# Query tiles of a chunk-causal attention stage in groups of eight key blocks, differential heads first, and the last stage's loads issued from the expert stage

## The chip, the cores and the metric

The kernel runs on one core of one Trainium2 chip. The metric is the device time of one execution in microseconds, the median of several runs. All data is float32.

## What is computed

One encoder block over 1024 tokens of 1024 features: a modulated RMS norm, one input projection, two kinds of attention heads side by side, one output projection with a gated residual, a second norm, a top-4-of-32 router, 32 experts with a clamped SwiGLU, and a final norm.

```python
# 8 latent (MLA) heads, q and k 96 wide, v 64 wide:
p = softmax(mask(q k^T * 96**-0.5));  o = p v
# 4 differential heads, two score matrices each, v 128 wide:
w = softmax(mask(q1 k1^T)) - lam * softmax(mask(q2 k2^T));  o = w v
o_diff = rms_norm(o_diff, g_subln) * (1 - lambda_init)
x = x + gt1 * (concat(o_mla, o_diff) @ w_out)
h = rms_norm(x, g_norm2) * (1 + sc2) + sh2
x = x + gt2 * moe_ffn(h);  out = rms_norm(x, g_final)
# mask: a query reads the keys of its own chunk of 64 and of all earlier chunks
```

With tiles of 128 queries and blocks of 128 keys, query tile i reads i+1 key blocks: 36 (tile, block) pairs in all for each head.

## The kernel before, in words

The program is a row of blocks, each with one instruction stream for each engine and a barrier behind it: tables and modulation; a loop over the eight token tiles for the projections; the attention stage; the experts; the final norm. The change touches the last three.

**Attention.** `attention_plan()` writes one list of steps which TensorE, ScalarE and VectorE all walk, each doing its part of a step, so that the list is the program order of all three; semaphores join them. The units are (query tile i, head u), with u 0 to 7 the MLA heads and 8 to 11 the differential heads. A unit has one or two items, an item being one score matrix of 128 queries by 128(i+1) keys: 16 items a tile, 128 in all. The steps are:

- S, for an item: TensorE makes the scores (L873 for MLA heads, L878 for the halves of a differential head, which lie on rows 0 to 63 and 64 to 127 of the array), VectorE writes the mask (L1019) and takes the negated maximum (L1022), ScalarE takes exp with the row sum (L958). `scores_of` has four PSUM banks: items up to four key blocks wide go round four slots, wider ones round two.
- W, for a differential head: VectorE mixes the two exp matrices (L1030 to L1034).
- T: TensorE transposes the weights block by block (L890), four to a PSUM bank, and VectorE (L1048) and ScalarE (L969) by turns copy a bank out.
- PV, one unit behind: TensorE multiplies by the values (L901, L904), VectorE scales the result out (L1057).
- The tail of tile i-1 lies in the units of tile i, at the places that the table `tail` gives: sq and headnorm (L1064 to L1070, with a power by GpSimd in between), oT (transposes L847), mix0 and mix1 (output projection by halves L918, L1094 and L1096 behind them), norm (L1105), xT, router (L928), rank and slots. The last tile's tail stands behind everything.

SyncE loads the next tile's queries and stores each tile's x_acc and x_hat; GpSimd scatters the table of routed rows (L828).

**Experts.** 17 experts with up to 184 rows run `one_pass`, then 14 and those that a count read at run time adds run `narrow_pass` with at most 128 rows. In a narrow pass TensorE does 4 x 8 matmuls for gate and up (L1368), transposes the activation in four pieces (`turn_act`, L1359), which ScalarE copies out (`take_act`, L1452), and does 2 x 8 matmuls for the way down (L1388). GpSimd gathers rows, scatters results into x_acc and reads the row lists (L1242).

**Final norm.** Behind the barrier SyncE loads the gain and the eight tiles of x_acc (L1581, L1583), ScalarE takes sums of squares (L1601), VectorE the means (L1607), GpSimd the power (L1593), VectorE scales (L1615), SyncE stores (L1586).

## Time and profile before

| what | us |
|---|---|
| median of 3 runs (lowest to highest) | 2566.0 (2561.34 to 2571.85) |
| the profiled execution's own time | 2564.23 |
| its span | 2562.2 |
| attention: first score matmul to last head's result | 416.6 to 881.0 |
| last tile's tail | 881.0 to 924 |
| experts: first gathered rows turned to last scatter issued | 948 to 2524 |
| final norm: first DMA to end | 2536.9 to 2562.2 |

Times inside the program are counted from the start of the span. The profiled execution lies 1.8 us below the median of the three runs. A float32 matmul is shown as two matmul records with a weight load each, a transpose as one. Matmul records are pipelined and overlap, so a busy share near 100% does not say that TensorE is at its peak; the distance from one record to the next does.

### The profile page before, as it was taken

The numbers are of one execution on the slowest core, as the hardware profiler recorded it, in microseconds if no ns is written. First come the engines' busy times: TensorE is split into PE (matmuls) and PEld (weight loads), VectorE is DVE, ScalarE is ACT, GpSimd is POOL, SyncE is SP. The second block draws the span as 40 slices with busy tenths as digits, with TensorE's granted clock in tenths as the row PEclk, the third lists the DMA queues.
The fourth block names the chain that finished last, engine by engine and source line by source line (L and its number), as shares of the span: only waits on it lengthen the run. The fifth ranks groups of instructions, "written<-read, shape, count | busy, mean of one in ns | idle before, by whom it ended". The sixth has DMA issues, their size and how long they took to land. (4 is left out here: it accounts for less than half of the span.)

```text
span 2562.2 us, 32964 instructions
## 1 busy us (share of the span) xinstructions
PE 2395.8 (94%) x12248; PEld 1721.5 (67%) x12248; DVE 939.4 (37%) x2591; ACT 481.7 (19%) x1237; POOL 224.6 (9%) x268
## 2 busy tenths in 40 slices
PE   5999998988999859999999999999999999999993
PEld 2555555556666539999999999999944444444441
DVE  2555555566666522222222222222222222222222
ACT  1121213233333211111111111111111111111112
POOL 0000000000000010010011010111010101010001
PEclk9999997899999969999999999999999999999996
DMA  9222223111100058677777788878899999999984
GB/s 342 78 71 84 70 85 120 35 63 44 36 17 19 26 195 289 224 251 253 252 253 261 249 269 273 287 265 291 295 332 350 343 348 351 350 345 348 349 286 147
DMA packets 276421, 547.54 MB, mean 214 GB/s; under 512 B 11518, under 2 KB 45908, under 8 KB 274364
## 3 DMA queue, kind: packets, MB, share of 16 engines
q1 hardware_dynamic: 263180, 508.05, 56.0%
q0 software_dynamic: 13104, 37.64, 6.1%
q8 instruction: 89, 1.46, 0.2%
q14 instruction: 48, 0.39, 0.0%
HBM read 506.48 MB, written 39.17 MB: 213 GB/s over the span
## 5 line engine op out<-in xcount | busy, mean ns | idle before, releaser
L1327 PE MATMUL scores<-arena 128*128 128x136 f32 (+10 forms) x4352 | 574.8, 293 | 0.0
L1327 PEld LDWEIGHTS scores<-arena 128*128 128x128 f32 x4352 | 571.4, 196 | 0.0
L1368 PE MATMUL scores<-arena 128*128 128x512 f32 x960 | 420.5, 591 | 0.0
L1368 PEld LDWEIGHTS scores<-arena 128*128 128x128 f32 x960 | 179.1, 189 | 215.9 <-issue 215.9
L1345 PE MATMUL bank<-arena 128*128 128x136 f32 (+10 forms) x2176 | 291.4, 292 | 0.0
L1345 PEld LDWEIGHTS bank<-arena 128*128 128x128 f32 x2176 | 285.1, 189 | 0.0
L1388 PE MATMUL bank<-arena 128*128 128x512 f32 x480 | 215.2, 595 | 8.0 <-ACT arena L1452 8.0
L1543 DVE TENSOR_SCALAR arena<-scores,arena 128x136 f32<-128x136 f32 (+10 forms) x136 | 51.2, 376 | 401.0 <-PE scores L1327 401.0
L511 PE MATMUL scores<-arena 128*128 128x512 f32 (+2 forms) x512 | 185.8, 523 | 3.1 <-ACT arena L578 3.1
L1388 PEld LDWEIGHTS bank<-arena 128*128 128x128 f32 x480 | 87.6, 190 | 105.1 <-issue 89.9
L511 PEld LDWEIGHTS scores<-arena 128*128 128x128 f32 x512 | 97.4, 192 | 86.0 <-issue 57.8
L1443 ACT ACTIVATE arena<-arena 128x136 f32<-128x136 f32 (+10 forms) x136 | 45.0, 331 | 584.2 <-DVE arena L1543 584.2
L1513 DVE TENSOR_TENSOR arena<-scores,arena 128x512 f32<-128x512 f32 x60 | 41.5, 691 | 298.4 <-PE scores L1368 298.4
L1556 DVE TENSOR_SCALAR arena<-bank,arena 128x136 f32<-128x136 f32 (+10 forms) x136 | 59.3, 436 | 249.2 <-PE bank L1345 249.2
L958 ACT ACTIVATE arena<-scores,arena 128x128 f32<-128x128 f32 (+7 forms) x128 | 94.8, 740 | 231.8 <-DVE arena L1022 229.7
L1253 POOL DMA_INDIRECT x_acc<-arena x49 | 76.9, 1570 | 571.8 <-issue 471.6
L1246 POOL DMA_INDIRECT arena<-x_hat,arena x50 | 48.5, 970 | 866.0 <-PE scores L1300 845.9
L1426 ACT ACTIVATE arena<-scores,arena 128x128 f32<-128x128 f32 (+11 forms) x264 | 101.7, 470 | 114.6 <-PE scores L1300 114.6
L1458 ACT ACTIVATE arena<-arena 128x256 f32<-128x256 f32 x60 | 25.0, 417 | 499.2 <-DVE arena L1515 499.2
L918 PE MATMUL bank<-arena 128*128 128x512 f32 x256 | 116.6, 608 | 2.1 <-issue 1.3
L1022 DVE TENSOR_REDUCE arena<-scores 128x1 f32<-128x128 f32 (+7 forms) x128 | 97.0, 758 | 4.4
L890 PEld LDWEIGHTS bank<-arena 128*128 128x128 f32 x432 | 51.5, 146 | 64.9 <-DVE arena L1032 42.2
(262 smaller groups left out, 2271.0 us busy)
## 6 DMA issues: line engine op xcount, KB each, us to landing
arena<-in_w_gate_up_dram SPq DMA_DIRECT2D x128, 2048.0 KB, 9.1
arena<-in_w_down_dram SPq DMA_DIRECT2D x64, 2048.0 KB, 9.0
arena<-in_w_ada_dram SPq DMA_DIRECT2D x33, 512.0 KB, 3.8
arena<-in_b_gate_up_dram SPq DMA_DIRECT2D x15, 1024.0 KB, 9.8
arena<-in_x_dram SPq DMA_DIRECT2D x17, 512.0 KB, 4.2
arena<-in_w_ada_dram SPq DMA_DIRECT2D x4, 2048.0 KB, 16.2
arena<-in_b_down_dram SPq DMA_DIRECT2D x15, 512.0 KB, 12.3
arena<-in_w_in_dram SPq DMA_DIRECT2D x3, 2048.0 KB, 21.8
```

The lines of the kernel that those rows point to most:

```text
L511: m = pe.matmul(bank[b][:, 0:n], hT[:, k, :], win[:, k, lo:lo + n], start=(k == 0), stop=(k == KD - 1))
L890: m = pe.transpose(b[:, (k - g) * P:(k - g + 1) * P], exps_of(n, k * P, (k + 1) * P), ident)
L918: m = pe.matmul(b[:, :], oT[:, k, :], wout[:, k, h * 512:(h + 1) * 512], start=(k == 0), stop=(k == KD - 1))
L958: act.activation(exps_of(n, 0, kw), scores_of(n, 0, kw), ACT.Exp, bias=nmax[:, n % 8:n % 8 + 1], scale=1.0, accum_out=sums[:, n % 8:n % 8 ...
L1022: v.tensor_reduce(nmax[:, n % 8:n % 8 + 1], scores_of(n, 0, kw), AX_X, ALU.max, negate=True).then_inc(s_max, 1)
L1253: pool.indirect_dma_start(x_acc, bass.IndirectOffsetOnAxis(ap=idx[0:rows_, at_, b, 0:1], axis=0), y[0:rows_, b, :], None, compute_op=ALU.a ...
L1327: m = pe.matmul(bank[j % 4][:, half * 256:half * 256 + n], w_slot[j // JP][:, k, lo:lo + 255:2], xT[:, k, 0:n], start=(k == 0), stop=(k == ...
L1345: m = pe.matmul(bank[4 + m_ % 2][:, 0:n], w_slot[NJ + m_ // MP][:, k, lo:lo + P], actT[:, k, 0:n], start=(k == 0), stop=(k == KD - 1))
L1368: m = pe.matmul(bank[q][:, :], xT[:, k, 0:P], w_slot[q][:, k, :], start=(k == 0), stop=(k == KD - 1))
L1388: m = pe.matmul(bank[4 + q][:, :], actT[:, k, 0:P], w_slot[NJ + q][:, k, :], start=(k == 0), stop=(k == KD - 1))
L1426: m = act.activation(xT[:, k, 0:n], bank[g][:, kk * CAP:kk * CAP + n], ACT.Identity, bias=sh2[:, k:k + 1], scale=a2[:, k:k + 1])
L1556: v.tensor_scalar(yT[:, m_, 0:n], bank[4 + m_ % 2][:, 0:n], bc[:, 2, m_:m_ + 1], gt2[:, m_:m_ + 1], ALU.add, ALU.mult).then_inc(s_yev, 1)
```

## The change

**Groups.** `SUPERS = ((3,), (4, 2), (5, 1), (6, 0), (7,))`: the query tiles come in five groups. The group of tile 3 has four key blocks, each of the others eight, since two tiles of a group lie side by side in one item (tile 4's five blocks and tile 2's three, and so on). There are 60 units in place of 96 and 80 items in place of 128. An item of two tiles has two masks, two maxima, two exps and two row sums; its T step is two full PSUM banks; its PV step fills two pieces of one bank, scaled out by one VectorE instruction. Each item has two banks of the four, by turns, and one of four exp buffers (eight narrow or four wide ones before).

**Order in a group.** The differential heads come first. W of the next head is put behind T and PV of the present one. sq and headnorm run inside the group, after the differential heads. A group of two tiles leaves two tails for the next group, at places set by `first` and `second`. The last group is tile 7 alone; its tail, without sq and headnorm, stands at the end.

**Gate.** GpSimd multiplies w_out by gt1 once (eight instructions of 128x1024), and VectorE's two passes over each half (L1094, L1096) become one addition. x has two buffers `xb`.

**Narrow pass.** The last `turn_act` stands before the fifth of the first eight down matmuls, not the seventh.

**End.** SyncE, at the end of its expert stream, waits for all scatters and loads the eight x_acc tiles and then the gain; the last block's own loads are gone.

```diff
-    units = [(i, u) for i in range(NT) for u in range(HM + HD)]
-    tail = {0: "sq", 1: "headnorm", 2: "oT", 3: "mix0", 4: "mix1", 6: "norm", 7: "xT", 8: "router", 9: "rank",
-            10: "slots"}
+    units = [(s, u) for s in range(NS) for u in (*range(HM, HM + HD), *range(HM))]
+    alone = ((0, "oT"), (2, "mix0"), (3, "mix1"), (5, "norm"), (6, "xT"), (7, "router"), (8, "rank"), (10, "slots"))
+    first = ((0, "oT"), (1, "mix0"), (2, "mix1"), (4, "norm"), (5, "xT"), (6, "router"), (7, "rank"), (8, "slots"))
+    second = ((3, "oT"), (4, "mix0"), (5, "mix1"), (7, "norm"), (8, "xT"), (9, "router"), (10, "rank"), (11, "slots"))
+    heads = ((HD + 1, "sq", 0), (HD + 2, "headnorm", 0), (HD + 3, "sq", 1), (HD + 4, "headnorm", 1))
...
-        if u >= HM:
-            put("W", i, u)
-        while scored < item(NT, 0) and scored <= last + (3 if scored // 16 < WIDE else 2):
+        if not n:
+            put("W", s, u)
+        while scored < 16 * NS and scored <= last + 2:
             put("S", scored // 16, scored)
             scored += 1
-        put("T", i, u)
+        put("T", s, u)
         if n:
             put("PV", *units[n - 1])
-        if i and u in tail:
-            put(tail[u], i - 1, 0)
+        if n + 1 < len(units) and units[n + 1][1] >= HM:
+            while scored <= item(*units[n + 1]) + 1:
+                put("S", scored // 16, scored)
+                scored += 1
+            put("W", *units[n + 1])
...
+                pool.wait_ge(s_w2, 48)
+                pool.wait_ge(s_gt1ev, 2)
+                for k in range(KD):
+                    pool.tensor_tensor(wout[:, k, :], wout[:, k, :], xh, ALU.mult).then_inc(s_wg, 1)
...
-                        v.tensor_tensor(x1[:, cut], bank[7][:, :], gt1b[:, cut], ALU.mult).then_inc(s_m7ev, 1)
-                        v.wait_ge(s_m7ev, 4 * i + h + 1)
-                        ins = v.tensor_tensor(x1[:, cut], x1[:, cut], x2[:, cut], ALU.add)
+                        v.tensor_tensor(xb[:, i % 2, cut], bank[7][:, :], xb[:, i % 2, cut], ALU.add).then_inc(s_m7ev, 1)
...
+                sp.wait_ge(s_sc, more * 16 + 16 * (NMAIN + NWIDE))
+                for i in range(NT):
+                    sp.dma_start(fin[:, i, :], x_acc[i * P:(i + 1) * P, :]).then_inc(s_fin[i], 16)
+                sp.dma_start(gfb, g_final.rearrange("(o d) -> o d", o=1).broadcast_to((P, D))).then_inc(s_gf, 16)
...
-                            if q == 0 and k == KD - 2:
+                            if q == 0 and k == KD // 2:
                                 turn_act(i, NJ - 1)
...
-                sp.dma_start(gfb, g_final.rearrange("(o d) -> o d", o=1).broadcast_to((P, D))).then_inc(s_gf, 16)
-                for i in range(NT):
-                    sp.dma_start(fin[:, i, :], x_acc[i * P:(i + 1) * P, :]).then_inc(s_fin[i], 16)
```

VectorE, one differential unit of the last tile before: W (L1030 to L1034), then the two items of the next head, the copy of the transposed weights, and the result of the unit before.

```order
L1030 RECIPROCAL arena<-arena 128x1
L1031 SCALAR_TENSOR_TENSOR arena<-arena 128x1
L1032 SCALAR_TENSOR_TENSOR arena<-arena 128x1024
L1034 RECIPROCAL arena<-arena 128x1
L1019 MEMSET scores 64x64
L1022 TENSOR_REDUCE arena<-scores 128x1
L1019 MEMSET scores 64x64
L1022 TENSOR_REDUCE arena<-scores 128x1
L1048 COPY arena<-bank 128x512
L1057 TENSOR_SCALAR arena<-bank,arena 128x128
```

VectorE, the first differential unit of group (5, 1) in the changed kernel: the two items of the next head (L1099, L1101, two parts each), the copy (L1131), the result (L1140), then W of the next head (L1110 to L1116).

```order
L1099 MEMSET scores 64x64
L1101 TENSOR_REDUCE arena<-scores 128x1
L1099 MEMSET scores 64x64
L1101 TENSOR_REDUCE arena<-scores 128x1
L1131 COPY arena<-bank 128x512
L1140 TENSOR_TENSOR arena<-bank,arena 128x2x64
L1110 RECIPROCAL arena<-arena 128x2
L1111 SCALAR_TENSOR_TENSOR arena<-arena 128x2
L1113 SCALAR_TENSOR_TENSOR arena<-arena 128x768
L1113 SCALAR_TENSOR_TENSOR arena<-arena 128x256
L1116 RECIPROCAL arena<-arena 128x2
```

What moved is W: it stood ahead of the next head's items and directly ahead of its own transposes, and stands now at the end of the unit before, with a whole unit between it and its transposes.

TensorE, the down matmuls of a narrow pass: the pair of transposes of `turn_act` (L1359 before, L1449 now; the others of its register rows are left out) among the first eight matmuls (L1388 before, L1478 now). Before:

```order
L1388 MATMUL bank<-arena 128x512 [waits s_actd,s_wd4,s_yev]
L1388 MATMUL bank<-arena 128x512
L1388 MATMUL bank<-arena 128x512 [waits s_actd]
L1388 MATMUL bank<-arena 128x512
L1388 MATMUL bank<-arena 128x512 [waits s_actd]
L1388 MATMUL bank<-arena 128x512
L1356 REGISTER_ALU
L1359 MATMUL bank<-arena 128x128 [waits s_actd,s_actr]
```

And now:

```order
L1478 MATMUL bank<-arena 128x512 [waits s_actd,s_wd4,s_yev]
L1478 MATMUL bank<-arena 128x512
L1478 MATMUL bank<-arena 128x512 [waits s_actd]
L1478 MATMUL bank<-arena 128x512
L1446 REGISTER_ALU
L1449 MATMUL bank<-arena 128x128 [waits s_actd,s_actr]
L1449 MATMUL bank<-arena 128x128
L1478 MATMUL bank<-arena 128x512 [waits s_actd]
```

The transposes moved up by two matmuls; four matmuls lie now between them and the pair that reads their result.

SyncE at the end of the changed kernel: the loads (L1325, L1326) stand ahead of the barrier, the stores (L1665) behind it.

```order
L1325 DMA arena<-x_acc 128x1024 [waits s_sc]
L1325 DMA arena<-x_acc 128x1024 x7
L1326 DMA arena<-in_g_final_dram 128x1024
L1287 UNCONDITIONAL_BRANCH
L1661 UNCONDITIONAL_BRANCH [waits barrier_Pool_Activation_PE_DVE_SP_release]
L1665 DMA out_dram<-arena 128x1024 [waits s_res] x8
```

Before, the gain and the eight tiles were issued behind the barrier, the gain first; now the tiles come first and the gain last.

## Rows read from the trace of the kernel before

**Rows 1.** The page: granted clock of TensorE in 40 slices, in tenths.
```profile
PEclk9999997899999969999999999999999999999996
```

**Rows 2.** Stretches of attention: busy by engine (x instructions), granted clock, DMA share, GB/s.
```profile
416.60:464.10 47.50, 44.05 (x159) 29.40 (x160) 27.42 (x114) 13.97 (x60) 1.02 (x1) 0.74 0.28 105
416.60:881.00 464.40, 424.07 (x2154) 287.51 (x2154) 301.05 (x861) 158.03 (x412) 38.73 (x42) 0.94 0.13 44
```

**Rows 3.** The waits, who waited for whom: total us, times, longest.
```profile
PEld bank L890 <- DVE arena L1032: 42.2, 31, 3.9
```

**Rows 4.** Timeline of TensorE in tile 7: start, us, what, how many.
```profile
857.37 2.00 PE L878 MATMUL scores<-arena 64*128 64x512 f32 x8
```

**Rows 5.** Timeline of VectorE in tile 7: results of units scaled out.
```profile
799.28 0.34 DVE L1057 TENSOR_SCALAR arena<-bank,arena 128x128 f32<-128x128 f32 x1
811.86 0.28 DVE L1057 TENSOR_SCALAR arena<-bank,arena 128x64 f32<-128x64 f32 x1 [0.40 <-PE bank L901]
...
864.25 0.34 DVE L1057 TENSOR_SCALAR arena<-bank,arena 128x128 f32<-128x128 f32 x1
870.52 0.34 DVE L1057 TENSOR_SCALAR arena<-bank,arena 128x128 f32<-128x128 f32 x1
```

**Rows 6.** Groups by form in attention: busy us, mean ns of one, idle before.
```profile
L1022 DVE TENSOR_REDUCE arena<-scores 128x1 f32<-128x640 f32 x16 | 13.2, 825 | 0.5
L1022 DVE TENSOR_REDUCE arena<-scores 128x1 f32<-128x384 f32 x16 | 8.9, 557 | 0.5
L958 ACT ACTIVATE arena<-scores,arena 128x640 f32<-128x640 f32 x16 | 12.7, 793 | 32.7 <-DVE arena L1022 32.4
L958 ACT ACTIVATE arena<-scores,arena 128x384 f32<-128x384 f32 x16 | 9.3, 580 | 25.0 <-DVE arena L1022 24.7
L958 ACT ACTIVATION_READ_ACCUMULATOR arena<-scores,arena 128x1 f32 x128 | 24.7, 193 | 0.0
L1032 DVE SCALAR_TENSOR_TENSOR arena<-arena 128x1024 f32<-128x1024 f32 x4 | 5.1, 1286 | 0.1
```

**Rows 7.** Timeline of the last tile's tail.
```profile
884.56 1.43 PE L847 MATMUL bank<-arena 128*128 128x128 f32 x8 [3.96 <-DVE arena L1070]
887.27 9.45 PE L918 MATMUL bank<-arena 128*128 128x512 f32 x16 [1.28 <-issue]
897.50 7.14 PE L918 MATMUL bank<-arena 128*128 128x512 f32 x16 [0.78 <-DVE arena L1094]
```

**Rows 8.** Groups: small and whole-row instructions of GpSimd, and VectorE's beside them.
```profile
L825 POOL TENSOR_TENSOR arena<-arena 128x1 f32<-128x1 f32 x8 | 4.4, 546 | 211.8 <-DVE arena L1006 211.8
L1006 DVE TENSOR_SCALAR arena<-arena 128x1 f32<-128x1 f32 x8 | 1.2, 154 | 9.7 <-ACT arena L986 9.7
```

**Rows 9.** Group of the down matmuls; timeline of the last narrow pass.
```profile
L1388 PE MATMUL bank<-arena 128*128 128x512 f32 x480 | 215.2, 595 | 8.0 <-ACT arena L1452 8.0
...
2505.02 5.33 PE L1388 MATMUL bank<-arena 128*128 128x512 f32 x12
2506.19 2.19 ACT L1426 ACTIVATE arena<-scores,arena 128x128 f32<-128x128 f32 x6
2506.21 0.43 DVE L1520 TENSOR_TENSOR arena<-arena 128x256 f32<-128x256 f32 x1
```

**Rows 10.** Timeline of the end: table read after the last scatter, loads, first mean.
```profile
2530.09 0.79 POOL L1242 DMA_DIRECT2D arena<-table  x1 [5.87 <-issue]
2537.34 4.13 SPq L1583 DMA_DIRECT2D arena<-x_acc  x8
2543.83 0.15 DVE L1607 TENSOR_SCALAR arena<-arena 128x1 f32<-128x1 f32 x1 [21.99 <-ACT arena L1601]
```

**Rows 11.** DMA of L1583, then L1242, then w_out (L797): issue to landing.
```profile
DMA to landing us min/median/max: 5.2/8.0/10.8
DMA to landing us min/median/max: 2.2/7.3/10.1
DMA to landing us min/median/max: 15.3/15.3/15.3
```

More of the change, by code:

```diff
@@ L78, in __call__, with parts_of @@
         self.eng.wait_ge(self.sem, self.base + self.done)
-def attention_plan():
-    units = [(i, u) for i in range(NT) for u in range(HM + HD)]
-    tail = {0: "sq", 1: "headnorm", 2: "oT", 3: "mix0", 4: "mix1", 6: "norm", 7: "xT", 8: "router", 9: "rank",
-            10: "slots"}
+SUPERS = ((3,), (4, 2), (5, 1), (6, 0), (7,))
+ORDER = [t for tiles in SUPERS for t in tiles]
+NS = len(SUPERS)
+def parts_of(s):
+    at, out = 0, []
+    for part, t in enumerate(SUPERS[s]):
+        out.append((part, t, at, t + 1))
+        at += t + 1
+    return out
@@ L90, in attention_plan, with put, tails @@
     scored = 0
     steps, group = [], 0
-    def put(kind, i, u):
+    def put(kind, s, u):
         nonlocal group
-        steps.append((kind, i, u, group))
+        steps.append((kind, s, u, group))
         if kind == "T":
-            group += i // 4 + 1
+            group += (blocks_in(s) + 3) // 4
         elif kind in ("oT", "xT"):
             group += 2
-    for n, (i, u) in enumerate(units):
-        last = item(i, u) + (0 if u < HM else 1)
+    def tails(s, u):
+        j = ORDER.index(SUPERS[s][0])
+        if len(SUPERS[s]) == 1:
+            for at, kind in alone:
+                if at == u:
+                    put(kind, j, 0)
+        else:
+            for d, plan in ((0, first), (1, second)):
+                for at, kind in plan:
+                    if at == u:
+                        put(kind, j + d, 0)
@@ L103, in attention_plan @@
+    for n, (s, u) in enumerate(units):
+        last = item(s, u) + (0 if u < HM else 1)
         while scored <= last:
@@ L771, in hybrid_block, with column, queries, o_of @@
         group_of = {(kind, i, u): g for kind, i, u, g in steps}
+        misc_of = {(kind, i): n for n, (kind, i) in enumerate(
+            (kind, i) for kind, i, u, g in steps if kind in ("mix0", "mix1", "router", "rank"))}
+        var_of = {(kind, i): n for n, (kind, i) in enumerate((kind, i) for kind, i, u, g in steps if kind in ("sq", "mix1"))}
         def scores_of(n, lo, hi):
-            at_ = 512 * min(slots_of(n, 4))
-            return scores[:, at_ + lo:at_ + hi]
+            return scores[:, n % 2 * D + lo:n % 2 * D + hi]
         def exps_of(n, lo, hi):
-            at_ = 512 * min(slots_of(n, 8))
-            return pbuf[:, at_ + lo:at_ + hi]
+            return pbuf[:, n % 4, lo:hi]
+        def column(n, part):
+            return n % 8 * 2 + part
+        def queries(s):
+            return sum(32 * len(SUPERS[q]) for q in range(s % 2, s + 1, 2))
+        def o_of(j):
+            t = ORDER[j]
+            s = next(s for s in range(NS) if t in SUPERS[s])
+            return o_sb[:, s % 2, SUPERS[s].index(t), :]
+        def super_of(j):
+            return next(s for s in range(NS) if ORDER[j] in SUPERS[s])
         def evacuated(eng, g):
@@ L857, in _ @@
                 for h in range(2):
[L858 removed]
+                    m = pe.matmul(bank[6 + h][:, :], ones, o_sb[:, 0, 0, h * 512:(h + 1) * 512], start=True, stop=True)
                 m.then_inc(s_gt1T, 1)
```

333 lines of the change are left out of this document (180 added, 153 removed).

## The prediction

> **What bounds the kernel now.** I read the granted clock by slices first. It is full through the experts and low at four places: the start, the turn from the projections to attention, the turn to the experts, and the end [rows 1]. The experts take 1.58 of the 2.56 ms, and there TensorE waits for almost nothing; the only wait in a pass that the change touches is 8.0 us in all, for the last copy of the transposed activation [rows 9]. So the experts can give back at most that.
>
> Attention is another matter. From its first score matmul to the last head's result it takes 464.4 us at a mean clock of 0.94; in its first 47.5 us the clock is 0.74 [rows 2]. The reader should look at two things. First, that early stretch holds 159 matmul records, 3.3 a microsecond, where the whole has 2154 in 464.4, 4.6 [rows 2]: where items are small the rate is low, only partly by the clock. The small tiles pay fixed prices per item. Second, what holds up the weight loads of the transposes is the mixing of differential heads, 31 times, 42.2 us [rows 3].
>
> What would TensorE need without waits? In tile 7 three MLA units of eight blocks take 811.86 - 799.28 = 12.6 us [rows 5], 4.2 each, and nearly all of that is matmuls one behind the other. For a differential head the scores of both halves run beside each other: 8 records of 512 columns in 2.00 us [rows 4], where 16 such records one behind the other take 7.14 [rows 7], 8 of them 3.6. So a differential unit of eight blocks needs about 4.5. A tail needs two halves of the output projection at 7.0 and about 4 us (my estimate from the 1.43 of eight transposes [rows 7]) for two sets of transposes and the router: 18. With 36 blocks a head: 4.5 times eight blocks, each (8 x 4.2 + 4 x 4.5), = 232, and 7 tails = 126, together some 358 us at full clock. The clock costs up to 0.06 x 464 = 28 more. Of 464 us some 80 are therefore waits, about 10 a tile, whatever its size.
>
> **The change part by part.** None of it takes matmul work away; the same blocks are scored, transposed and multiplied. It divides the waits over five groups rather than eight, and puts long matmuls beside the differential heads. I go through the groups.
>
> *A differential unit of eight blocks in two parts.* Before, with one part, such a unit took 870.52 - 864.25 = 6.3 us [rows 5]. With two parts VectorE takes maxima of 825 and 557 ns for each item [rows 6], with two masks about 1.65, and ScalarE exps of 793 and 580 and two sum reads of 193 ns [rows 6], 1.76. The circle is: two maxima 3.3, the second exp 1.8, then W of the next head, 1286 ns for 1024 columns [rows 6] and with its small instructions and the second piece 2.0; sum 7.1, with hops about 7.5. TensorE needs 4.5 of it. So W one head ahead takes away the wait of the transposes, and what is late next is the circle itself: TensorE now waits at the next scores, some 3 us a unit. It is hidden where a half of the output projection (7.0) lies in the unit: then TensorE needs 11.5 and nothing waits. A MLA unit stays at 4.2 to 4.4; VectorE needs 1.65 + 0.3 + 0.7 for it.
>
> *Group (3), no tail:* a half-clock start as before. The circle with half the columns and in one part I put at 4.4 (the 7.5 above less its second pieces and half its columns); four such units and a lead-in of 6, then eight MLA units at 2.5: 44, with the first scores of the next group 46.
> *Group (4, 2), one tail:* differential units 8.6 (VectorE also copies oT), 7.5, 11.5, 11.5; eight MLA units 34; xT, router and rank 3; hops: 78.
> *Groups (5, 1) and (6, 0), two tails each:* differential units 8.6, 11.5, 11.5, 7.6; MLA 34, two halves 14, two xT, two routers, one oT 5: 92. In units 6 to 8 VectorE has norms, sq and router for two tiles and needs 6 us against 5 of TensorE: 2 more. 94 each.
> *Group (7), two tails:* the circle is 6.3: 92.
> Sum 46 + 78 + 94 + 94 + 92 = 404 against 464.4. For dips of the clock and for GpSimd's products I add 4: 408, that is **-56**.
>
> *GpSimd's products of w_out.* No row has one. Below: the 1.29 us in which VectorE does two inputs of 1024 columns [rows 6]. Above: GpSimd takes 546 ns for one column where VectorE takes 154 [rows 8], 3.5 times as long, so 4.6. Eight are 10 to 37 us, from about 427: the load of w_out is issued as the stage begins, near 412, and lands 15.3 later [rows 11]. The first that queue behind them on GpSimd are the powers of tile 3's head norm, wanted at about 450, on which VectorE waits in order; at 4.6 each that costs up to 10 us, at 2 nothing. I take the lower end as nearer, since a fixed part makes the ratio of the small instruction too high, and charge 2.
> The Trainium skill, GPSIMD Engine Reference (the table of 2048-column additions), gives 4497 ns for two float32 inputs; half of it, an estimate, is 2.2 us here, 18 for eight, and the sum would stay. The same skill, SBUF — State Buffer, Who interferes with whom, says that a VectorE instruction with two SBUF inputs and a GpSimd instruction that reads SBUF lock each other out. No run here shows it yet; by that rule two or three mixings of group (3) would wait for a product, 5 us more in all.
>
> *Queries behind stores.* SyncE now stores both tiles of a group and waits for them before it loads the next queries. The second norm lies in unit 7, the first score that needs them in unit 10, 11 us later; a store, a load and four query loads take about 10. Nothing, up to 3 us in each of two groups.
>
> *Last tail:* sq and headnorm no longer stand before it, so the 3.96 of waiting [rows 7] goes; one VectorE pass less behind the second half 0.7; and the first half took 9.45 and not 7.1 [rows 7], at half clock after the wait. If the wait goes I give half of that back: **-6**.
>
> *Narrow pass:* the fifth down matmul comes 8 records, 3.5 us, after 2505.02, at 2508.5; the activation is ready at 2506.6 and ScalarE is busy until 2508.4 with other copies [rows 9]. So the transposes do not wait, and the copy ends 1.2 us before the seventh matmul. The whole 8.0 goes: **-8**. Cover gone, it would be the same 8.0.
>
> *End loads.* They leave at about 2530.1, when the last scatter has landed and GpSimd goes on, not at 2537.3 [rows 10]. But VectorE's first instruction waits for the gain, now last of nine loads on the queue. Before, the last tile landed 10.8 us after its issue [rows 11] near 2541, at 2551.8, while stores took part of the rate; alone, nine loads should need some 13.3 (my estimate; with stores in between they took 14.9): 2543.4. The first mean was at 2543.83 [rows 10]. Behind it VectorE has the same work for eight tiles. And the table reads that the barrier waits for, 2.2 us landing at the quiet end, take 7.3 in the middle of the experts [rows 11]; beside nine loads they may take as long, and the barrier falls near 2541. So **0**, between -6 and +2.
>
> **The sum**, against the profiled execution's own 2564.23 (1.8 below the median of the three): -56 - 6 - 8 + 0 = -70, that is 2494.
>
> **The rivals.**
> *A. As above:* the groups at 404 + 4. 2494, range 2480 to 2510. Chance 0.58.
> *B. The waits stay:* TensorE and VectorE share one order, and a group of two tiles has more cross-waits, so the 80 us remain and only clock (10 of the 28), last tail and narrow passes give. For it: VectorE is busy 301 of 464 us [rows 2], and with the same work in 408 it would be at 72%. Against it: the MLA units of tile 7, where TensorE waits hardly at all. -10 - 6 - 8: about 2540, with mixtures from 2515. Chance 0.17.
> *C. All is hidden:* the circle overlaps better than I think and the groups have 15 us of waits: 358 + 15 + clock 15 = 388, and the end gives 4. 2470. Chance 0.15.
> *D. Slower:* the two score slots of two banks. Before, items up to four blocks had four slots, now all have two. If the next scores waited for the exp two items back in MLA units too, each of the 60 units would cost more. The maximum, exp and scores of one slot take 1.65 + 1.76 + 1.8 = 5.2, so two items in 5.2, 2.6 an item, well under 4.2; it would need 70 / 60 = 1.2 us more per unit than the forecast to be no gain and 1.4 to be slower. Then 2580. Chance 0.04.
> *E. No change:* the saved waits turn up in clock. If the throttle granted half through all of group (3) and half of the next, 30 us of matmuls would cost 30 more, and with B that is 2566. Chance 0.06.
>
> **How the numbers follow.** A measurement of this kernel tells about 0.5%, 13 us, from no change. A, B and C are all faster by more than that but for the edge of B. Faster 0.9, same 0.05, slower 0.05. The range for 8 in 10 takes in C and most of B: 2468 to 2532.
>
> **What would show it.** The wait of the transposes for the mixing near zero; differential units without projection at 7 to 8 us, MLA units of eight blocks at 4.2 to 4.5; 46, 78, 94, 94, 92 between the groups; no wait before the down matmuls; first mean of the last block at its old distance from the last scatter, VectorE waiting for the gain. Wrong it would be if groups of two tiles took over 100, if the head norm of tile 3 waited for GpSimd, or if the queries came late.

## The result and the profile after

Over 4 runs the changed kernel has a median of 2535.43 us (2530.66 to 2540.26), against 2568.93 (2561.34 to 2572.06) for the kernel before on the same chip: the ratio is 0.9882, 95% interval 0.9859 to 0.9904. It is faster, by 33.5 us (1.2%) where 70 were forecast, and lies 3.4 us above the upper end of the range. The profiled execution has a span of 2533.5 us, 28.7 less than before.

| stretch | before | after | difference | forecast |
|---|---|---|---|---|
| up to the first score matmul | 416.6 | 415.9 | -0.7 | 0 |
| attention, to the last head's result | 464.4 | 455.3 | -9 | -56 |
| last tail, to the first expert matmul | 70.5 | 64.7 | -6 | -6 |
| first to last expert matmul | 1568.1 | 1556.4 | -11.7 | -8 |
| last matmul to the end | 42.6 | 41.1 | -1.5 | 0 |

So nearly all that is missing is missing in attention. Here are its five groups, by windows of the trace after. The columns are the stretch, its length, busy time and records of TensorE's matmuls, its weight loads, VectorE, ScalarE and GpSimd, then the mean granted clock, the DMA share and GB/s. The last row is the whole of attention.

```profile
415.94:474.18 58.24, 47.95 (x208) 31.14 (x208) 41.64 (x100) 20.19 (x51) 20.43 (x9) 0.79 0.32 98
474.18:558.40 84.22, 81.83 (x450) 59.08 (x450) 56.91 (x155) 33.16 (x89) 7.79 (x7) 0.94 0.12 35
558.40:667.32 108.92, 102.33 (x520) 72.44 (x520) 64.59 (x183) 37.34 (x101) 10.42 (x11) 0.94 0.13 42
667.32:780.80 113.48, 109.39 (x512) 75.53 (x512) 63.41 (x174) 36.63 (x95) 11.33 (x12) 0.86 0.10 34
780.80:871.24 90.44, 88.84 (x464) 60.07 (x464) 49.36 (x130) 29.49 (x62) 7.76 (x10) 0.96 0.08 30
415.94:871.24 455.30, 430.35 (x2154) 298.26 (x2154) 275.91 (x736) 156.80 (x394) 57.73 (x48) 0.91 0.13 44
```

Against 46, 78, 94, 94 and 92 the groups take 58.2, 84.2, 108.9, 113.5 and 90.4 us. The records are the same 2154 as in [rows 2], but the mean clock is 0.91 and not 0.94. The second view is how TensorE did in the last third of the fourth group, with the same columns:

```profile
747.00:757.00 10.00, 8.37 (x60) 7.00 (x60) 7.61 (x27) 5.37 (x14) 3.92 (x4) 1.00 0.51 163
757.00:768.00 11.00, 11.00 (x36) 7.36 (x34) 4.10 (x14) 2.08 (x5) 0.00 (x0) 0.53 0.00 0
768.00:778.00 10.00, 10.00 (x36) 6.89 (x36) 5.59 (x16) 1.69 (x3) 0.63 (x1) 0.50 0.00 0
```

TensorE is busy without a gap and yet at half clock, so a busy share of 1.00 hides a loss: 36 records in 10 us where 60 ran before (transposes follow each other every 0.21 us and not every 0.11). Three MLA units took 9.4, 9.7 and 7.0 us there.

To separate the two, I worked two sums out of the trace for every kernel below. "Half clock" is the time at 1.2 GHz by the clock record; "waits" is the time in attention in which no matmul runs, from the starts of the records at 0.107 us a record of up to 128 columns and 0.427 of 512 at full clock, twice that at half clock, records that overlap counted once. From before to after, waits fall from 77 to 49 us. Half clock rises from 59 to 86 us, and what matmuls lose by it, half of the part of it in which they run, from 25 to 39. What is left is matmul work at full clock, and it rises too, from 362 to 368: the scores of the differential heads, whose two halves no longer always run beside each other, take 48 us for 44. So 77 + 25 + 362 = 464 became 49 + 39 + 368, some 455. The Trainium skill, TensorE: Matmul & The Clock Gate, Terms, puts the penalty at the throttled time times the share of pulses left out, which is half: 43 of 86, an estimate. The records give 39, since TensorE also waited in a part of that time.

The clock does not fall more often than before, it stays down longer. Inside attention it falls eight times in either kernel. Each time it stays at half for 3.4 or 6.8 us before; in the changed kernel three stretches, at 474.4, 559.7 and 669.0, last 10.2 us, and the one from 757.7 lasts 20.5. What TensorE did at the first and the third of these, and the stretch ahead of the one from 757.7, with the columns of the windows above:

```profile
474.49 2.31 PE L916 MATMUL bank<-arena 128*128 128x128 f32 x8 [2.34 <-DVE arena L1140]
667.71 0.63 PE L916 MATMUL bank<-arena 128*128 128x128 f32 x4 [2.74 <-DVE arena L1140]
750.00:757.70 7.70, 7.70 (x52) 6.22 (x51) 5.41 (x20) 3.74 (x11) 3.92 (x4) 1.00 0.47 146
```

The first three turns from one group to the next begin with a wait of the tail's first transposes for the result of the last head, and the clock falls there. At 757.7, in the last units of the fourth group, it falls after 7.7 us without a gap, among them transposes and matmuls of 64 and 32 columns.

What waits remain at the transposes, by groups of attention (after; the line is the transposes of units in the first two rows, of tails in the third):

```profile
L961 PEld LDWEIGHTS bank<-arena 128*128 128x128 f32 x432 | 55.7, 156 | 33.8 <-issue 19.3 <-DVE arena L1113 11.8 <-ACT arena L1032 0.5
L961 PE MATMUL bank<-arena 128*128 128x128 f32 x432 | 66.9, 302 | 6.0 <-DVE arena L1113 6.0
L916 PE MATMUL bank<-arena 128*128 128x128 f32 x116 | 20.3, 302 | 16.2 <-DVE arena L1140 6.8 <-ACT arena L1044 5.3 <-DVE arena L1131 3.4
```

The wait for the mixing, 42.2 us on weight loads before [rows 3], is 11.8. Most of it is in group (3), where GpSimd makes its products of w_out. GpSimd, and then VectorE's small instruction (L1111) and mixing (L1113):

```profile
426.45 19.41 POOL L887 TENSOR_TENSOR arena<-arena 128x1024 f32<-128x1024 f32 x8 [17.31 <-DMA arena<-in_b_router_dram]
```
```profile
424.80 0.22 DVE L1111 SCALAR_TENSOR_TENSOR arena<-arena 128x1 f32<-128x1 f32 x1
425.06 0.75 DVE L1113 SCALAR_TENSOR_TENSOR arena<-arena 128x512 f32<-128x512 f32 x1
429.88 1.24 DVE L1111 SCALAR_TENSOR_TENSOR arena<-arena 128x1 f32<-128x1 f32 x1
431.15 2.80 DVE L1113 SCALAR_TENSOR_TENSOR arena<-arena 128x512 f32<-128x512 f32 x1
```

A product takes 2.43 us. The same mixing takes 0.75 before they begin and 2.80 beside them, the small instruction 1.24 and not 0.22.

The last tail, whose rows answer to [rows 7]:

```profile
871.57 1.06 PE L916 MATMUL bank<-arena 128*128 128x128 f32 x8 [0.36 <-issue]
873.91 8.72 PE L991 MATMUL bank<-arena 128*128 128x512 f32 x16 [1.28 <-DVE arena L1166]
883.41 7.14 PE L991 MATMUL bank<-arena 128*128 128x512 f32 x16 [0.78 <-DVE arena L1174]
```

The wait of 3.96 is gone. The narrow down matmuls (answer to [rows 9]) now show no idle time where 8.0 stood:

```profile
L1478 PE MATMUL bank<-arena 128*128 128x512 f32 x480 | 213.7, 592 | 0.0
```

And the end (to [rows 10]): the last scatter, the eight tile loads and the gain on SyncE's queue, the table reads, and behind the barrier ScalarE's and VectorE's first instructions.

```profile
2495.41 1.59 POOL L1343 DMA_INDIRECT x_acc<-arena  x1 [30.34 <-DVE arena L1621]
2501.65 4.05 SPq L1325 DMA_DIRECT2D arena<-x_acc  x8
2504.34 0.76 POOL L1332 DMA_DIRECT2D arena<-table  x1 [0.48 <-issue]
2505.74 1.94 SPq L1326 DMA_DIRECT2D arena<-in_g_final_dram  x1
2514.52 1.06 ACT L1680 ACTIVATE arena<-arena 128x1024 f32<-128x1024 f32 x1 [27.58 <-PEq L1287]
2518.05 0.21 DVE L1686 TENSOR_SCALAR arena<-arena 128x1 f32<-128x1 f32 x2 [23.42 <-DMA arena<-in_g_final_dram]
```

VectorE waits for the gain as forecast, 3.5 us longer than ScalarE waits for the barrier.

### The profile page after: what moved, and what is told of

Its sections match the earlier page's. It is cut to its first block, busy times and chain, and to the rows that moved or that the text cites. A ratio compares the mean times of both kernels' runs of the same rounds, so it can differ in the third digit from the quotient of the medians.

```text
span 2533.5 us, 32581 instructions
## 1 busy us (share of the span) xinstructions
PE 2396.3 (95%) x12248; PEld 1731.1 (68%) x12248; DVE 910.7 (36%) x2461; ACT 480.5 (19%) x1219; POOL 244.7 (10%) x276
## 4 chain that ended last, share of the span: by engine, by line
PE 62%; DMA 1%; POOL 0%; issue 0%; DVE 0%; SPq 0%; POOLq 0%; DVEq 0%
PE scores L1417 22%; PE scores L1458 16%; PE bank L1435 11%; PE bank L1478 8%; PE scores L1390 2%; PE bank L1401 1%; PE bank L1449 1%; DMA arena<-in_g_final_dram 0%; DMA arena<-x_hat,arena 0%; DMA x_acc<-arena 0%; POOL arena L1672 0%; DVE arena L1694 0%; SPq L1325 0%; POOLq L804 0%; DVEq L1660 0%
## 5 line engine op out<-in xcount | busy, mean ns | idle before, releaser
L1478 PE MATMUL bank<-arena 128*128 128x512 f32 x480 | 213.7, 592 | 0.0
L1478 PEld LDWEIGHTS bank<-arena 128*128 128x128 f32 x480 | 87.6, 190 | 93.6 <-issue 90.0
L1032 ACT ACTIVATE arena<-scores,arena 128x512 f32<-128x512 f32 (+7 forms) x128 | 93.9, 737 | 231.8 <-DVE arena L1101 231.5
L1101 DVE TENSOR_REDUCE arena<-scores 128x1 f32<-128x512 f32 (+7 forms) x128 | 96.9, 757 | 4.4
```

Source lines behind the costliest of these rows:

```text
L1032: m = act.activation(exps_of(n, b0 * P, (b0 + kb) * P), scores_of(n, b0 * P, (b0 + kb) * P), ACT.Exp, bias=nmax[:, c_:c_ + 1], scale=1.0, ...
L1101: m = v.tensor_reduce(nmax[:, c_:c_ + 1], scores_of(n, b0 * P, hi), AX_X, ALU.max, negate=True)
L1478: m = pe.matmul(bank[4 + q][:, :], actT[:, k, 0:P], w_slot[NJ + q][:, k, :], start=(k == 0), stop=(k == KD - 1))
```

## The experiments

All are timed against the kernel before. Where a few us matter, the stretch of the trace is the better measure.

**1. The narrow passes alone.** The kernel before with this:

```diff
-                            if q == 0 and k == KD - 2:
+                            if q == 0 and k == KD // 2:
```

> The kernel before, with one edit: in the narrow passes the transposes of the activation follow the fifth matmul and not the seventh. Theory 1, the whole difference of the expert stretch between the two traces comes from this edit: 0.8 us a pass in 15 passes, 12 us, so about 2556, and the stretch from the first to the last narrow down matmul falls from 658 to 646 us. Theory 2, the edit gives only the 8.0 us of recorded waits as forecast, and the other 4 us of the stretch come from the changed end or from chance: about 2560 and 650 us.

Measured: 2556.10 us (2550.64 to 2560.32), ratio 0.9962, 0.9941 to 0.9982. The window from first to last expert matmul, of before and of this kernel:

```profile
951.53:2519.59 1568.06, 1560.04 (x8745) 1206.31 (x8744) 403.26 (x1054) 226.19 (x584) 146.57 (x126) 1.00 0.85 293
```
```profile
955.63:2511.90 1556.27, 1556.27 (x8744) 1206.67 (x8744) 403.41 (x1054) 226.21 (x584) 146.57 (x126) 1.00 0.85 295
```

11.8 us less, and the changed kernel's stretch is 1556.4. Theory 1 holds: the edit gives 12 us, half as much again as the recorded waits. The ends of matmul records are modelled, so the idle time behind them can be shown too short.

The trace says one thing more. Attention, which this edit does not touch, took 469.1 us in it, with 75 us at half clock, where the trace of before has 464.4 and 59; the waits are 76 and 77. So waits can be compared between single traces, and sums of half clock only when they differ by more than some 16 us.

**2. The products of w_out later.** The kernel after; in GpSimd's program:

```diff
-                for k in range(KD):
-                    pool.tensor_tensor(wout[:, k, :], wout[:, k, :], xh, ALU.mult).then_inc(s_wg, 1)
...
                         pool.tensor_tensor(st2[:, cut], st2[:, cut], mhalf[:, 0:cut.stop - cut.start], ALU.pow).then_inc(s_rstd2, 1)
+                        if kind == "sq" and i == 0:
+                            for k in range(KD):
+                                pool.tensor_tensor(wout[:, k, :], wout[:, k, :], xh, ALU.mult).then_inc(s_wg, 1)
```

> The kernel after, with one edit: GpSimd makes its eight products of w_out behind the first power of the head norm, when the mixings of the differential heads of group (3) are over. Theory 1, the products held up two mixings of that group (2.80 us instead of 0.75, and 1.2 instead of 0.2 for the small instruction ahead of each): no mixing of group (3) over 0.9 us, the group falls from 58.5 to about 52.5 us, the time by 6 to about 2529. Theory 2, group (3) is long because its clock is at half while its matmuls are small, and the mixings lay beside that: the group stays at 57 to 59 us and the time at 2535.

Measured: 2531.20 (2525.30 to 2536.12), ratio 0.9871, 0.9848 to 0.9893. The last mixing of group (3), then group (3) and attention as windows:

```profile
434.14 0.22 DVE L1111 SCALAR_TENSOR_TENSOR arena<-arena 128x1 f32<-128x1 f32 x1
434.40 0.75 DVE L1113 SCALAR_TENSOR_TENSOR arena<-arena 128x512 f32<-128x512 f32 x1
```
```profile
417.39:477.59 60.20, 55.17 (x208) 35.67 (x208) 37.24 (x99) 21.35 (x55) 19.92 (x9) 0.69 0.30 93
417.39:868.90 451.51, 430.60 (x2154) 299.25 (x2154) 271.60 (x736) 156.93 (x394) 57.21 (x48) 0.91 0.13 44
```

All four mixings are at 0.75, so the products were the cause of the long ones. Group (3) is not shorter all the same: its second and third differential units take 3 to 4 us and not 7, but then the clock goes to half from 450.0 to 487.6, and 0.79 becomes 0.69. In this trace the clock took what the mixings gave.

**3. The mixing at its old place.** The kernel after without the W one head ahead:

```diff
-        if not n:
+        if u >= HM:
             put("W", s, u)
...
-            put("W", *units[n + 1])
```

> The kernel after, with one edit: each head's mixing stands ahead of its own transposes, as before, and not one head ahead. Theory 1, the early mixing is what takes the wait away: 20 differential units wait again some 2 us each as the 31 of before did (66 us on weight loads and matmuls together), where they now wait 18 in all: attention goes from 455.5 to about 480 us, the time to 2560. Theory 2, the circle of two maxima, exp and mixing sets the pace of a differential unit whatever the order, so the wait only changes its name: attention within 6 us of 455.5, the time 2535 to 2541.

Measured: 2533.05 (2530.75 to 2536.93), ratio 0.9879, 0.9863 to 0.9896. Its transposes' weight loads and attention:

```profile
L956 PEld LDWEIGHTS bank<-arena 128*128 128x128 f32 x432 | 54.5, 154 | 34.9 <-DVE arena L1108 18.2 <-issue 14.2 <-ACT arena L1027 0.5
```
```profile
416.56:873.97 457.41, 429.44 (x2154) 296.49 (x2154) 274.37 (x736) 157.01 (x394) 57.82 (x48) 0.91 0.13 43
```

18.2 us and not 11.8, attention 2 us longer, and no difference in the time. Theory 2 holds, and the early mixing is worth next to nothing. What took most of the waits away is therefore the rest of the grouping; that groups have 20 differential units for 32, with projections beside them, is the likely part of it, but was not tried by itself.

**4. The projections spread over the group.** The same work; for two tiles the halves lie in units 1, 3, 8 and 10:

```diff
-    first = ((0, "oT"), (1, "mix0"), (2, "mix1"), (4, "norm"), ...
-    second = ((3, "oT"), (4, "mix0"), (5, "mix1"), (7, "norm"), ...
+    first_far = ((0, "oT"), (1, "mix0"), (3, "mix1"), (4, "norm"), ...
+    second_far = ((6, "oT"), (8, "mix0"), (10, "mix1"), (11, "norm"), ...
```

> The kernel after, with the halves of the output projection spread over a group and its turn: units 2 and 8 for one tile, 1, 3, 8 and 10 for two, the rest of the second tail in the next group (the last group keeps its tails early), and the queries of the next group loaded ahead of the stores. The same work on every engine. Theory 1, the clock falls at the turns because eight units in a row have no long matmuls but the scores: the half-clock time in attention falls from 86 to about 50 us, attention from 455 to about 440, the time to about 2520. Theory 2, what makes the units long is the circle of the differential heads and not the clock: two of their units lose the cover of a projection, 2 to 3 us each in three groups, and attention goes to about 463, the time to 2543.

Measured: 2537.55 (2535.77 to 2538.32), ratio 0.9896, 0.9880 to 0.9913.

```profile
416.02:873.20 457.18, 421.18 (x2154) 290.00 (x2154) 275.72 (x736) 156.67 (x394) 55.83 (x48) 0.92 0.13 43
```

Each theory is half right. Half clock falls from 86 to 69 us and its cost from 39 to 29, but the waits rise from 49 to 61. In sum nothing.

**5 to 7. Fillers at the turns, and a control.** Matmuls whose result nobody uses, ahead of the scores of an item:

```diff
+                        if n >= 12 and (n % 16 >= 12 or n % 16 <= 1):
+                            fill(scores_of(n, 0, 512), 1)   # 2 in run 6; in run 7: n >= 16 and 4 <= n % 16 <= 10, 2
```

> The kernel after, with one filler matmul of 512 columns (its result is not used) ahead of the scores of each of the last four items of a group and of the first two of the next, 25 in all, in the path, where nothing hides them: 25 times 0.446 = 11 us of work added. Theory 1, the clock falls at the turns because TensorE does too little a microsecond there: with the fillers the half-clock stretches at the turns (10 us each at 474, 560 and 669, 20 us at 758) shrink to half or less, and attention stays within 4 us of its 455.5. Theory 2, the clock has nothing to do with what the items hold: the stretches stay and attention grows by 11 to 14 us.

> The same with two fillers an item, 50 in all, 22 us of work added. Theory 1: no half-clock stretch is left at the turns behind group (3), so some 22 us of the 45 that half clock costs are given back, and attention again stays within 5 us of 455.5. Theory 2: attention grows by 22 to 27 us, to about 480.

> A control for the two-filler run: the same 28 places times two fillers (each of two matmul records of 0.446 us, so 50 us of work), but in the middle of the groups, where the output projections lie and the clock is already full, and none at the turns. Theory 1, what counts is the work at the turns: the half-clock time stays at 75 to 90 us, little is given back, and attention grows by 42 to 50 us to about 500. Theory 2, any work added to attention gives the clock back: half clock near 41 us and attention near 480, as in the two-filler run.

The first two expectations have the filler too cheap. A matmul of 512 columns is two records, 0.89 us, and there are 28 places: 25 us are added in the first, 50 in the others (112 records, 2266 less 2154). Measured: one filler 2552.28 (ratio 0.9950, 0.9931 to 0.9969), two 2561.67 (0.9989, 0.9975 to 1.0003), the control 2581.37 (1.0047, 1.0022 to 1.0073). Attention with one filler, with two, and in the control:

```profile
416.87:892.10 475.23, 454.85 (x2210) 307.88 (x2210) 275.38 (x737) 157.02 (x394) 57.20 (x48) 0.91 0.13 42
```
```profile
416.98:897.70 480.72, 457.94 (x2266) 304.08 (x2266) 276.20 (x737) 156.83 (x394) 57.16 (x48) 0.96 0.13 42
```
```profile
416.73:920.75 504.02, 481.40 (x2266) 315.44 (x2266) 276.00 (x737) 157.02 (x394) 57.73 (x48) 0.93 0.12 40
```

The same 50 us of work make attention 25.4 us longer at the turns and 48.7 in the control. At the turns half clock falls from 86 to 41 us, its cost from 39 to 18: that is 21 of the 25 us that come back. In the control half clock is 68, below the 75 to 90 of theory 1 and above the 41 of theory 2, and its cost 31. The medians agree that the control is the dearer, by 15 to 20 us.

But the control does not show that only the turn counts. Its first fillers (L921) stand directly behind the turn:

```profile
473.17 3.56 PE L921 MATMUL scores<-arena 128*128 128x512 f32 x4
```

There, and at 568.7, the clock is full again after 3.4 us, where the kernel after has 10.2. Of the control's 68 us at half clock 31 are one stretch from 671.1, which stands beside a wait for late queries (see the end of this section). And its fillers come between the two halves of differential scores, which take 56 us for 48. Of the 23 us between the two attentions 13 are the cost of half clock, 8 these scores and 2 waits. What is shown is that long matmuls added at a turn or directly behind it shorten the time at half clock. That they do so at the turns alone, and whether the waits or the small matmuls there bring the clock down, is not. With one filler an item half clock stays at 85, but 44 of it are again one stretch, from 657.5, beside late queries. Fillers never pay for themselves.

**8. Fillers in the waits, and the gain first.** 47 fillers where TensorE waits at the start of attention, in group (3), in the last tail and before the first pass; and at the end:

```diff
                 sp.wait_ge(s_sc, more * 16 + 16 * (NMAIN + NWIDE))
+                sp.dma_start(gfb, g_final...).then_inc(s_gf, 16)
                 for i in range(NT):
                     sp.dma_start(fin[:, i, :], x_acc[i * P:(i + 1) * P, :]).then_inc(s_fin[i], 16)
-                sp.dma_start(gfb, g_final...).then_inc(s_gf, 16)
```

> The kernel after, with fillers where TensorE waits anyway (5 ahead of the first matmuls of attention, 9 ahead of the waits for the mixing in group (3), 19 in the last tail, 14 ahead of the first expert pass), and the load of the final gain issued first and not last of the nine end loads. For the fillers, theory 1: work in the waits keeps the clock up, so half clock falls from 24 to under 10 us in group (3) and from 41 to under 15 between 894 and 939; group (3) 52 us instead of 58, last tail to first expert matmul 61 instead of 64.5. Theory 2: the fillers lie on the path at half clock and cost 5 to 10 us in place of giving them. For the gain, theory 1: VectorE's scaling starts as soon as the barrier has fallen, 2 to 3.5 us earlier, last matmul to end 38 instead of 41.1. Theory 2: the barrier, or the landing of the tiles, decides: no change.

Measured: 2540.22 (2538.62 to 2542.08), ratio 0.9905, 0.9888 to 0.9922. Group (3) and most of the last tail, and VectorE's first instruction at the end:

```profile
420.00:478.90 58.90, 49.96 (x226) 29.26 (x226) 43.40 (x99) 20.19 (x51) 20.41 (x9) 0.94 0.27 81
880.20:927.00 46.80, 40.60 (x131) 19.01 (x131) 12.00 (x50) 4.19 (x12) 10.16 (x12) 1.00 0.26 96
```
```profile
2520.49 0.15 DVE L1710 TENSOR_SCALAR arena<-arena 128x1 f32<-128x1 f32 x1 [19.88 <-ACT arena L1704]
```

The clock stays at 1.00 through the last tail and at 0.94 in group (3), yet last tail to first expert matmul is 62.3 us for 64.7, where the changed kernel and its variants without these fillers have 61.4 to 65.5, and group (3) takes 58.9 for 58.2; the first scores come 4 us late, behind the fillers. Where TensorE mostly waits for others, full clock is worth little. For the gain theory 1 holds: VectorE no longer waits for it but for ScalarE, and last matmul to end is 38.4 us for 41.1. The three traces with the gain first have 38.1 to 38.4 there, the nine of the changed kernel and its variants with the gain last 39.9 to 41.1, with 40.2 in the middle: it is worth 2 us. The time as a whole is no better than the kernel after's; in the trace attention is 5 us longer, with 41 us at half clock from 653.9, beside late queries.

**9. The groups in reverse order.**

```diff
-SUPERS = ((3,), (4, 2), (5, 1), (6, 0), (7,))
+SUPERS = ((7,), (6, 0), (5, 1), (4, 2), (3,))
```

> The kernel after, with the groups in the reverse order: (7), (6, 0), (5, 1), (4, 2), (3). The group without tails now has long items, and the group with short items has two tails in it. The same work on every engine. Theory 1, short items and waits at the start are what keeps the clock at half there, and the two projections beside group (3) cover its waits: attention 455.5 falls to about 435, half clock from 86 to under 60 us. Theory 2, the clock stays low after the turn from the projections whatever comes, and then costs more, since the items of tile 7 hold twice the matmuls: attention 460 to 470.

Measured: 2527.50 (2526.15 to 2532.90), ratio 0.9851, 0.9834 to 0.9868.

```profile
416.34:872.90 456.56, 431.32 (x2154) 299.99 (x2154) 274.08 (x736) 156.35 (x394) 58.13 (x47) 0.91 0.13 44
```

The profiled execution, 2531.0, shows attention no shorter, with one half-clock stretch of 44.4 us from 669.2; the median is lower than its span, so other executions may have had less of it. Group (3), with two tails in it, has no half clock and 66.6 us. The first unit takes 22.1, beside the products. Inconclusive by its trace.

**10 and 11. The kernel after once more, and the three edits that gave together:** reversed order, late products, gain first.

> The kernel after, unchanged, for a second trace of it and for its time on the same chip as the others. Theory 1, the stretches of half clock belong to the program: they begin at the same places (474, 560, 669, 758) within a few us, and sum to 80 to 90 us in attention. Theory 2, they are chance: other places and a sum that differs by over 20 us, and then no difference of a few us between single traces can be read as an effect of an edit.

> The kernel after with three edits that the runs so far point to: the groups in the order (7), (6, 0), (5, 1), (4, 2), (3), the products of w_out behind the first power of the head norm, and the final gain first of the end loads. Theory 1, the three add up, since each works in a place of its own: 8 from the order, 4 from the products (the first unit of the reversed order, 22.1 us, has the long mixings beside them), 2 from the gain: 2535 less 14, 2521, span some 2518. Theory 2, the clock takes back what the attention edits give, since TensorE's work is the same: 2530 to 2533.

Measured on the same chip: the kernel after 2530.97 (2526.51 to 2534.80), ratio 0.9852, 0.9832 to 0.9873; the three edits 2520.82 (2511.90 to 2524.50), ratio 0.9815, 0.9794 to 0.9836. Groups four and five and the whole of attention of the kernel after in its second trace:

```profile
667.32:780.80 113.48, 109.40 (x512) 75.48 (x512) 63.39 (x174) 36.63 (x95) 11.35 (x12) 0.86 0.10 34
780.80:871.24 90.44, 88.83 (x464) 60.06 (x464) 49.37 (x130) 29.33 (x62) 7.91 (x9) 0.96 0.08 30
415.94:871.24 455.30, 430.78 (x2154) 297.56 (x2154) 276.31 (x737) 157.01 (x394) 57.94 (x48) 0.91 0.13 44
```

The half-clock stretches begin at 474.1, 559.5, 668.7 and 757.4, where they began at 474.4, 559.7, 669.0 and 757.7, and sum to 86 us again. In these two traces they belong to the program. But the two executions are near in time, 2535.2 and 2534.4 us; over all eight of this kernel, 2526.5 to 2540.3, the mean clock goes from 0.968 to 0.959, so the amount of half clock is not fixed. The groups with the three edits:

```profile
416.89:488.20 71.31, 67.01 (x384) 47.74 (x384) 50.79 (x106) 29.97 (x57) 19.96 (x9) 0.98 0.26 82
488.20:574.80 86.60, 83.69 (x450) 61.77 (x450) 57.01 (x155) 33.26 (x89) 7.80 (x7) 0.92 0.11 34
574.80:682.70 107.90, 102.04 (x520) 71.58 (x520) 64.64 (x184) 37.36 (x101) 10.42 (x11) 0.94 0.13 42
682.70:784.90 102.20, 96.78 (x500) 66.33 (x500) 60.76 (x175) 35.39 (x95) 10.13 (x11) 0.95 0.12 38
784.90:851.50 66.60, 62.12 (x300) 38.74 (x300) 37.04 (x125) 20.57 (x56) 8.25 (x10) 1.00 0.11 40
```

Attention is 434.6 us, half clock 41 with a cost of 19, and the waits are still 47: in this trace nearly the whole gain is clock. It is the fastest execution of its five, and the median is 10.2 below the kernel after, about what the sum of the three said (14). The runs of the two do not overlap.

**12. The last half of a group's projection moved to unit 8,** on top of these three.

> The reversed order with late products and early gain, and one more edit: of the four halves of the output projection in a group of two tiles the last lies in unit 8 and not 5 (and of the one-tile tail likewise as the groups give it), nearer to the turn, with the rest of that tail behind it and the next queries loaded ahead of the stores. Theory 1, work near the turn keeps the clock up there without work added: half clock in attention 20 to 30 us less than in the run without this edit, attention 8 to 12 us shorter, about 2511. Theory 2, as in the spread run: what the clock gives, VectorE's chain of the late tail takes back as waits, and the time stays within 3 us of the run without this edit.

Measured: 2519.71 (2513.42 to 2523.12), ratio 0.9816, 0.9800 to 0.9833; attention 439.7, half clock 49. No difference: theory 2.

**What the traces with one long stretch share.** Four traces have a stretch of 31 to 44 us at half clock across the turn to the fourth group: those of runs 5 (from 657.5), 7 (671.1), 8 (653.9) and 9 (669.2). In these four, in this order, TensorE waited there for the queries of that group:

```profile
657.45 2.03 PE L921 MATMUL scores<-arena 128*128 128x512 f32 x2 [1.47 <-DMA arena<-dq_scr]
669.57 2.31 PE L954 MATMUL scores<-arena 64*128 64x512 f32 x6 [0.84 <-DMA arena<-dq_scr]
654.70 3.78 PE L953 MATMUL scores<-arena 64*128 64x512 f32 x6 [2.17 <-DMA arena<-dq_scr]
670.79 3.78 PE L948 MATMUL scores<-arena 64*128 64x512 f32 x6 [2.86 <-DMA arena<-dq_scr]
```

In the other traces of the changed kernel and its variants no wait for queries is over 0.4 us, and no stretch at that turn over 14. No run changed the time of this load alone, so that the wait brings the long stretch is likely and not shown. If it does, queries 1 to 3 us late cost some 20 to 34 us more at half clock, up to 17 us, and this is one thing that can differ between executions of one kernel.

## Why the prediction was wrong, step by step

- **Waits of the transposes:** gone as forecast, for another reason. The grouping took them, not the early mixing (run 3). In all, the waits of attention fell by 28 us of the roughly 40 that the forecast of its groups implies. The reading of before was sound: 358 of work, up to 28 of clock and some 80 of waits, against 362, 25 and 77.
- **The circle of 7.5 us:** too long. Units without projection took 6.2 to 6.5. Units with one took 12.7 and not 11.5; with them came the unpaired scores of heads further on.
- **The groups at full clock:** close. Group (7) without any half clock took 87.1 in run 2, against 92. Taking for each unit of a two-tile group what it takes at full clock in one of these traces (8.0, 12.7, 12.8, 6.5, 11.2, 13.2, 6.0, 5.8, 6.3, 5.6, 4.7, 6.6) gives 99.4 against 94, and group (4, 2) 80 against 78. Together 8 us too little.
- **"For dips of the clock and for GpSimd's products I add 4": this term failed.** Groups two to five took 31 us more than at full clock: 113.5 less 99.4, 108.9 less 99.4, 84.2 less 80, 90.4 less 87.1. Their 61 us at half clock cost 29 of them by the records. Group (3) was 12 us over the forecast, which had a start at half clock in it. Two mixings, 2.05 and 1.02 more each, are 6 of the 12, and its 24 us of half clock cost 10; how the 12 divide is not shown, since in run 2 the 6 went and the group did not become shorter. 8 + 31 + 12 make 455 of 404. I had taken the clock of before, 0.94, as something that fewer waits would mend. It fell to 0.91 instead. The change puts all projections in a group's units 1 to 5 and leaves the turn with waits and small matmuls; that this is why the clock stays down longer there is argued. The fillers support it, and their control does not rule out another reason.
- **The products of w_out:** 2.43 us each, inside the bounds of 1.29 and 4.6. The Trainium skill's figure for a 2048-column addition (GPSIMD Engine Reference) halved to 2.2. The charge of 2 us was too small. That VectorE's instructions with two SBUF inputs and GpSimd's would lock each other out, by the Trainium skill, SBUF — State Buffer, Who interferes with whom, is what the rows show, 2.80 against 0.75, and the 5 us worked out by it were the better term for the mixings, which lost 6. Taking the collision away moved the loss into the clock in group (3), and left at most 4 us.
- **Queries behind stores:** 0, as forecast, in both traces of this kernel; the longest wait for a query load is 0.4 us. But four of its variants waited 0.8 to 2.9 us, and had a long stretch at half clock there. The prediction allowed up to 3 us for such a wait and nothing for what may hang on it.
- **Last tail:** -6, as forecast.
- **Narrow pass:** the mechanism was right and the size low, -12 for -8, as run 1 shows.
- **End loads:** -1.5 for 0, by the forecast mechanism, the gain last on the queue. It was worth 2 us more to have it first.

Of the rivals none came. The time is near that of B (2540), but the waits did not stay. E had the mechanism, with waits turning up as clock, at too small a chance and a different place: not at the start of attention, but at three turns and ahead of the fourth.

The Trainium skill, TensorE: Matmul & The Clock Gate, HAM oscillation, tells of the clock falling at waits for data between blocks of work. That was in reach before the result. Here the trace shows it at waits of 1.7 to 3.2 us at three turns, and also at 757.7, after 7.7 us without a gap.

Left open: why the clock, which in the kernel before falls as often and with more waits around it, comes back there after 3.4 or 6.8 us and not after 10.2 or 20.5. And what the three edits of run 11 give apart cannot be told: single traces differ in one stretch of 20 to 40 us at the turn to the fourth group.

## What to carry to other kernels

Removing waits from a stage in which TensorE's clock is sometimes at half does not give back their sum: price each stretch at the clock that it will have, and ask what TensorE has left to do where the long matmuls are moved away from. Read the mean clock beside the busy share, since busy 1.00 at 0.53 is half a stretch lost. Before a control is believed, look in its trace where the added work came to lie. A load that gates the first instruction behind a barrier belongs first on its queue, and a bulk product on GpSimd belongs where VectorE does not have two inputs in SBUF.

## What the runs showed of the hardware

TensorE went to half clock after 7.7 us without a gap and stayed there for 20.5 us, still without a gap, at the same place within 0.3 us in two executions. At half clock transposes followed each other every 0.21 us and not every 0.11. 50 us of added matmuls made attention 25 us longer at one set of places and 49 at another. Four traces with a wait of 0.8 to 2.9 us for one load had 31 to 44 us at half clock beside it; eight with at most 0.4 us of it had 14 or less there. VectorE's mixing of 512 columns took 2.80 us beside GpSimd's products and 0.75 without, and an instruction of one column 1.24 and not 0.22.
